# Loading a paged key and value cache with four consecutive tokens per partition

### Which function is being tuned?

```python
page_sum = jnp.sum(cache_k[layer_idx, page_table], axis=2)          # (8, 16, heads, 64)
kmean = sum over the 2 pages of a block / 256                        # 8 past blocks and the own one
gate  = einsum(q, kmean); the 3 past blocks with the highest gate are kept, for each sample and head
s = einsum(q, k) / 8 - slope[head] * (t - pos)                       # ALiBi, past tokens of kept blocks and own token
out = softmax(s) @ v
```

### What does the change do?

Partition p = 4 t + g of a slot now holds tokens 4 t to 4 t + 3 of the slot's page g, one behind the other: 8 KB that lie together both in memory and in the SBUF. A page covers 32 partitions, every fourth, and a slot's four pages cover all 128. A column group j of a slot therefore holds token j of each four of all its four pages. The table of distances follows that order. A block, two pages, is now the partitions with p mod 4 in {0, 1} or {2, 3} over all four column groups; so the gate matmuls multiply with a mask of two columns and sum over four groups, and the penalties are added by two matmuls, one for each half of the partitions, in place of one.

```diff
-                    sp.dma_start(dst[:, g, :], pages[bass.ds(ids[g], 1)].rearrange("o t d -> (o t) d")).then_inc(landed, 16)
+                    sp.dma_start(dst[g:P:GP], pages[bass.ds(ids[g], 1)].rearrange("o (t j) d -> (o t) j d", j=GP)).then_inc(landed, 16)
...
-            nc.gpsimd.tensor_copy(onesr, ones[0:32, 0:1]).then_inc(s_idr, 1)
+            for i in range(2):
+                chain(nc.gpsimd.memset(halfr[:, i].bitcast(F32), 0.0))
+                ins = nc.gpsimd.memset(halfr[:, i, :, 2 * i:2 * i + 2].bitcast(F32), 1.0)
+            ins.then_inc(s_idr, 1)
...
-                for k in range(NBLK):
-                    for t in range(2):
-                        ins = nc.tensor.matmul(ps[0:32, 5, k:k + 1], T[:, x, 2 * k + t, :], ones[:, 0:1],
-                                               start=t == 0, stop=t == 1)
+                for i in range(SLOTS):
+                    for j in range(GP):
+                        ins = nc.tensor.matmul(ps[0:32, 5, 2 * i:2 * i + 2], T[:, x, GP * i + j, :], headmask[:, 2:4],
+                                               start=j == 0, stop=j == GP - 1)
...
-                blocks = penx.rearrange("q k (o m) -> q k o m", o=1).to_broadcast([32, NBLK, 2, 32])
-                nc.tensor.matmul(ps[:, 4, :], onesr.to_broadcast([32, P]), blocks, start=False, stop=True).then_inc(s_penps, 1)
+                for i in range(2):
+                    half = halfr[:, i].rearrange("q t g -> q (t g)")
+                    blocks = penx[:, i:NBLK:2, :].rearrange("q k (o m) -> q k o m", o=1).to_broadcast([32, SLOTS, GP, 32])
+                    ins = nc.tensor.matmul(ps[:, 4, :], half, blocks, start=False, stop=i == 1)
+                ins.then_inc(s_penps, 1)
...
-    past = PAST - (np.arange(NPAGE)[None, :] * PAGE + tok[:, None])
+    g = np.arange(NPAGE)[None, :]
+    past = PAST - ((g - g % GP + tok[:, None] % GP) * PAGE + tok[:, None] // GP * GP + g % GP)
...
-    head = (tok[:, None] // DH == np.arange(2)[None, :])
+    head = np.concatenate([tok[:, None] // DH == np.arange(2)[None, :], tok[:, None] % GP // 2 == np.arange(2)[None, :]], 1)
```

More of the change, by code:

```diff
@@ L88, in build @@
         ftmp = at("ftmp", nc.sbuf_base - DA * 4, [P, 2, NPR], F32)
-        headmask = sb("headmask", [P, 2])
+        headmask = sb("headmask", [P, 4])
         pt = sb("pt", [1, NS * NPAGE], I32)
@@ L100, in build @@
         selr = at("selr", nc.sbuf_base - NTAIL * 2 * FT * 4, [P, NS])
+        halfr = at("halfr", nc.sbuf_base - (NTAIL - 2) * 2 * FT * 4, [32, 2, P // GP, GP])
         cst = sb("cst", [P, 2 * FT, NS])
@@ L142, in build @@
         identr = at("identr", nc.sbuf_base - (NPR - 4 * NS) * 4, [P, P])
-        onesr = at("onesr", nc.sbuf_base - (NPR - 4 * NS - P) * 4, [32, 1])
         ct = sb("ct", [P, NPR])
@@ L976, in own_products @@
                     ownT, qkT.rearrange("p t b -> p (t b)").rearrange("p (m o) -> p m o", o=1).to_broadcast([P, 32, 2]),
-                    headmask.rearrange("p (o s) -> p o s", o=1).to_broadcast([P, 32, 2]), ALU.mult).then_inc(s_own, 1)
+                    headmask[:, 0:2].rearrange("p (o s) -> p o s", o=1).to_broadcast([P, 32, 2]), ALU.mult).then_inc(s_own, 1)
             def gate_penalties(x):
```

### Where does the old version spend its time?

How to read it: one execution, slowest core, us unless ns; L and a number is a source line. 1 busy time by engine, 2 the same in 40 slices (tenths; PEclk the granted TensorE clock), 3 DMA queues, 4 the chain that set the end, 5 groups by cost and what they waited for, 6 DMA issues and landing times.

```text
span 446.5 us, 8259 instructions
## 1 busy us (share of the span) xinstructions
PE 416.1 (93%) x2911; PEld 341.0 (76%) x2911; DVE 296.0 (66%) x383; ACT 181.6 (41%) x694; POOL 104.4 (23%) x133
## 2 busy tenths in 40 slices
PE   4999999999999998999798989999999999999990
PEld 4588887876866774664364369999999999999990
DVE  0496999999799976944351264766666877534536
ACT  1476568653377334011110043455554456224201
POOL 1003033995255231100000436211222221000002
PEclk9999999999999999999999999999999999999997
DMA  8999999999999999999999953566666685968002
GB/s 294 385 329 386 385 388 379 370 357 390 398 386 372 351 393 387 386 386 386 386 377 386 304 166 111 159 178 189 189 182 170 166 215 155 234 174 212 24 1 97
DMA packets 109515, 124.85 MB, mean 280 GB/s; under 512 B 5775, under 2 KB 66920, under 8 KB 109466
## 3 DMA queue, kind: packets, MB, share of 16 engines
q1 hardware_dynamic: 101138, 107.55, 72.5%
q10 hardware_dynamic: 8336, 16.78, 10.5%
HBM read 121.90 MB, written 2.61 MB: 279 GB/s over the span
## 4 chain that ended last, share of the span: by engine, by line
PE 55%; DVE 18%; SPq 11%; issue 6%; DMA 5%; POOL 2%; ACT 1%; DVEq 0%; POOLq 0%; ACTq 0%
PE ps L1815 11%; PE ps L1816 11%; PE ps L1817 11%; SPq L354 8%; DVE qk L930 5%; DVE T L940 5%; PE ps L1432 4%; PE ps L1627 4%; PE ps L1708 3%; PE ps L1603 3%; PE ps L1629 3%; PE ps L1372 3%; DMA wring<-in_cache_v 2%; DMA KV<-in_cache_k 2%; POOL x1l L605 1%
## 5 line engine op out<-in xcount | busy, mean ns | idle before, releaser
L1177 DVE TENSOR_TENSOR wlo<-KV,whi 128x2048 fp32r<-128x2048 f32 (+1 forms) x24 | 61.8, 2576 | 57.1 <-ACT whi L832 29.1
L1432 PE MATMUL ps<-xT,wring 128*128 128x264 f32 x384 | 89.6, 389 | 0.0
L1432 PEld LDWEIGHTS ps<-xT,wring 128*128 128x128 f32 x384 | 71.9, 191 | 13.4 <-issue 1.7
L1815 PE MATMUL ps<-x1h,whi 128*128 128x264 f32 x256 | 73.8, 288 | 0.2
L930 DVE TENSOR_TENSOR qk<-KV,qk 128x1536 f32<-128x1536 f32 (+1 forms) x32 | 67.8, 2122 | 9.2 <-DMA KV<-in_cache_k 5.5
L1817 PE MATMUL ps<-x1h,wlo 128*128 128x264 f32 x256 | 72.7, 284 | 0.0
L1816 PE MATMUL ps<-x1l,whi 128*128 128x264 f32 x256 | 72.7, 284 | 0.0
L662 ACT ACTIVATE qk<-qk 128x64 f32<-128x64 f32 x216 | 51.8, 244 | 28.5 <-POOL qk L553 21.1
L940 DVE TENSOR_REDUCE T<-qk 128x24 f32<-128x1536 f32 (+1 forms) x32 | 58.4, 1827 | 0.0
L1815 PE MATMUL ps<-fh,whi 128*128 128x264 f32 x176 | 50.4, 286 | 0.1
L1816 PE MATMUL ps<-fl,whi 128*128 128x264 f32 x176 | 50.0, 284 | 0.0
(11 more groups left out here) (218 smaller groups left out, 578.9 us busy)
## 6 DMA issues: line engine op xcount, KB each, us to landing
KV<-in_cache_k SPq DMA_DIRECT2D x128, 256.0 KB, 7.3
KV<-in_w_ffn_up SPq DMA_DIRECT2D x32, 512.0 KB, 5.1
KV<-in_cache_v SPq DMA_DIRECT2D x60, 256.0 KB, 8.5
wring<-in_cache_v SPq DMA_DIRECT2D x56, 256.0 KB, 7.5
KV<-in_w_ffn_down SPq DMA_DIRECT2D x8, 1408.0 KB, 7.0
wring<-in_w_in ACTq DMA_DIRECT2D x5, 2048.0 KB, 15.1
zbuf<-in_cache_v SPq DMA_DIRECT2D x12, 256.0 KB, 6.0
zbuf<-in_w_ffn_up SPq DMA_DIRECT2D x3, 1024.0 KB, 11.5
```

What stands on the lines that cost most here:

```text
L1177: nc.vector.tensor_tensor(wlo[s][:, 0:n], w2[s][:, 0:n], whi[s][:, 0:n], ALU.subtract).then_inc(s_lo, 1)
L1432: ins = nc.tensor.matmul(ps[:, z_bank(n), 0:R], tile[k], xT[:, k, :], start=k == 0, stop=k == KT - 1)
L1815: nc.tensor.matmul(out, wh[k], xh[k], start=k == 0, stop=False)
```

### What were the times without the change?

| | |
|---|---|
| median of three runs | 447.73 us |
| span of the profiled execution | 446.5 us |
| TensorE busy | 416.1 us (93%) |
| VectorE, ScalarE, GpSimd busy | 296.0, 181.6, 104.4 us |
| moved by DMA | 124.85 MB in 109,515 packets, mean 280 GB/s |
| queue q1 (SyncE's loads and stores) | 101,138 packets, 107.55 MB |
| page load issued by SyncE, to landing | 7.3 us (keys), 8.5, 7.5 and 6.0 us (values, by home) |
| mean granted TensorE clock | 0.994 of full speed |

### Did it help?

The kernel now needs 1.4% more time.

The changed kernel takes 454.2 us (median of four runs, 453.81 to 456.09) against 448.03 us of the kernel before on the same chip: 1.0136 times as long, interval 1.0106 to 1.0165. It is 6.2 us slower. In the last two comparisons the kernel before once, and the kernel with eight new key slots once, ran at a mean granted clock of 0.56 and took 703 us; the medians count these two executions and the ratios do not.

A forecast was written before the change was run, and what follows sets the result against it. Loads were taken to bound only 185 to 247 us; 22 value slots winning 5.7 us, less about 0.2 us twice for penalties, were summed to -5.4 us, giving 442.3 us, range 438.5 to 451.

The forecast's parts named there:

- Each page becomes 32 packets of 8 KB in place of 128 of 2 KB, and they move faster.: Page loads: same bytes in 32 packets a page, 25.5 GB/s an engine, 10% more; a megabyte slot 2.46 us, not 2.72.
- the estimate from the 4 KB rows of w_out: Queues at 96 to 130 us: 89 ns for 2 KB, 166 ns for 4 KB, so an estimated 322 ns for 8 KB.
- The keys before 105 us gain nothing, since VectorE paces them: Key loads before 105 us: faster loads win nothing, as VectorE sets the pace there.
- the stretch from 185 to 247 us: Values, mixer product and early up tiles: loads bound only this stretch, where TensorE idles 7.2 us of 62.
- idle time of TensorE as the sign that loads matter: 130 to 247 us: TensorE busy 53.58 of 55 us until 185, so no gain there; 7.2 us idle after it.
- the sum: Whole kernel: value slots' gain of 5.7 us less the penalties' matmuls, about 0.2 us twice, stated as -5.4 us.
- 22 value slots x 0.26 us = 5.7 us won: Values 10 to 31 in the bounded stretch: each slot 0.26 us faster, 5.7 us, within TensorE's 7.2 us idle.
- The penalties' further matmul, 0.2 us twice.: Penalties: one more matmul for each half of the samples, costing about 0.2 us twice.
- The strongest way to the other side, two engines writing the same part of the SBUF at once.: Page loads: 32 rows dealt otherwise to 16 engines, pages a fifth slower, 12 us more, 460 us; slower 0.28.
- The slower outcome: Whole kernel: the changed kernel takes longer than the one before; chance 0.28.

The follow-up runs named there:

- the last two comparisons: Changed kernel with keys of samples 1 and 2 loaded as before, 450.85 us; new-form values plus only those keys in 8 KB runs, 452.46 us; both against 447.56.
- the kernel with eight new key slots: Against the kernel with only values in the new form, keys of samples 1 and 2 also in 8 KB runs: 452.46 us, 1.0089 to the kernel before.

### Why the prediction failed

The main cause of the 6.2 us: the keys in 8 KB packets take DMA time from the w_in block that is loaded beside them. It landed 14.8 us after its issue before, 1.0 us ahead of the matmuls that start on it at 53.03 us; after the change it took 21.3 us, TensorE stood idle until 58.86 us, and then ran 16 matmuls in 6.01 us in place of 3.56 at a granted clock of 0.50. With the new form on the keys alone the kernel took 454.03 us, on the values alone 446.75, and on the values and only the 8 key slots that run beside that w_in block 452.46, where the kernel before took 447.6 to 447.7. So these 8 slots cost some 4.6 us when they are added to the new values (ratios 1.0089 and 0.9987 to the kernel before), and 3.2 us come back when they alone are taken out of the full change. That is shown.

Point by point:

- **Each page becomes 32 packets of 8 KB in place of 128 of 2 KB, and they move faster.** Right. The packets fell by 24,576, which is 256 pages x 96, and a full queue moved 416 GB/s in place of 386: 8%, where the estimate from the 4 KB rows of w_out was 10%.
- **"The keys before 105 us gain nothing, since VectorE paces them", and so only the stretch from 185 to 247 us was priced.** This is the step that failed. It is true that faster keys win nothing there, but their packets were not alone. From 44 to 48 us w_in moved 0.80 MB before and 0.61 MB after, the pages 0.72 and 1.01 MB. The w_in block had 1.0 us of room, and what it took beyond that, TensorE stood idle. TensorE was busy 51.87 of the 52 us from 8 to 60 us before; the prediction looked for idle time of TensorE as the sign that loads matter, and found none there. Busy time showed only that the loads came just in time, not how much room they had. The 5.3 us by which the values start late are thus a term that the sum did not have.
- **22 value slots x 0.26 us = 5.7 us won.** Mis-sized. With the values alone in the new form the kernel won 0.6 us by the ratio (446.75 us against 447.70, interval 0.997 to 1.0005), and from the eleventh value slot to the last, the stretch of this term, 1.9 us. The term took the DMA rate as the only limit of the value loads and left out the time that SyncE needs to issue them. A page's load took 333 ns to issue and takes 472; a slot can start every 2.62 us and not 2.06, which is 400 GB/s at most, while a full queue would move 416. If a slot takes 2.62 us, and not the 2.46 of the sum, against 2.72 before, the 22 slots win an estimated 22 x 0.10 = 2.2 us, close to the 1.9 measured. Until 185 us the rate therefore fell, 378 to 364 GB/s with the values alone in the new form, and less was loaded ahead. With 0.51 us a slot more issue time the same kernel took 460.25 us, 13.5 us more, so there was next to no room in the issue. The whole change did win 4 us between 194 us and the end of the values, out of a delay of 10.2 us that it had made itself; with the new form on the keys alone only 0.3 us were won there.
- **The penalties' further matmul, 0.2 us twice.** Too small to matter, as forecast: with the old loads and all the rest of the change the kernel took 448.13 us against 447.70, ratio 1.0001. (With these 0.4 us the terms of the sum give -5.3 us and not the -5.4 stated, which changes nothing.)
- **The strongest way to the other side, two engines writing the same part of the SBUF at once.** Not what happened. With the same 32 rows to a page in 2 KB packets a full queue still moved 380 GB/s (386 before), and in 8 KB packets 416. The slower outcome had a chance of 0.28, but for another reason.

What is less settled: 2.9 us (1.0064, interval 1.0036 to 1.0092) stay when the 8 key slots are loaded as before (450.85 us against 447.56). In that kernel TensorE waits 1.21 us for the next w_in block, and the values come late between 170 and 185 us (busy 11.78 us of 15, 13.58 before). The full change loses 4.9 us between 130 and 194 us, where keys and values in the new form alternate in SyncE's order: TensorE waits 3.9 us for the ninth and tenth value slots (0.9 us before), and after that the clock is at 0.50 from 180 to 186 us. SyncE's longer issue of both fits this, but no run took it away by itself.

The Trainium skill ("DMA: Bandwidth & Descriptors", section "Issuing engines are not separate DMA queues") calls the time that a sequencer takes to initiate a DMA usually small beside the DMA itself. Here it is not: 0.47 us for the issue and 0.66 us from one page to the next (2.62 over 4), against 0.63 us that 256 KB take at 416 GB/s; the measurement decides.

### What carries over to other kernels?

Larger packets on one queue are not free for the other: look up what is loaded beside them, by which time it has to land, and how much room it has, before counting the gain. An engine that is 100% busy does not say that its loads have room; the landing time against the start of the first user does. And when packets get faster, compare the DMA time of a load with the time from one issue to the next, as the issuing queue may already be the next limit.

### What did the runs show of the hardware?

- The issue time on SyncE depends on the form of the load, at the same 256 KB: 333 ns (median) for 128 rows of 2 KB, 472 ns for 32 rows of 8 KB, 602 ns for 32 rows that each consist of four separate pieces of 2 KB. Fewer packets did not make it shorter.
- A full queue moved 386 GB/s with 2 KB packets and 416 GB/s with 8 KB packets (200 to 215 us).
- Two queues shared the DMA engines packet for packet with 2 KB packets on both (390 and 394 in 4 us) and, in the stretches from 46 to 50 us, with 8 KB on one of them (109 and 102, 105 and 104 in 2 us each; the latter 0.22 and 0.58 MB). From 44 to 46 us it was 190 and 82. Over the whole load, 2 MB took 21.3 us to land in place of 14.8.
- After 5.6 us of idle TensorE the granted clock was 0.50 of full speed (1.2 GHz) from 58 to 63 us, and 16 matmuls took 2.45 us longer. After waits of 1.74 and 2.12 us for value slots it was 0.50 from 180 to 186 us, and 26 instructions took 2.6 us longer.
